# Sums of squares in a decoder step: adds on GpSimd in place of matmuls by ones

### What does this kernel compute?

```python
def rms_norm(x, g, eps=RMS_EPS):
    xf = x.astype(jnp.float32)
    y = xf * lax.rsqrt(jnp.mean(xf * xf, axis=-1, keepdims=True) + eps)
    return (y * g.astype(jnp.float32)).astype(x.dtype)

def swiglu(xn, w_gate, w_up, w_down):
    h = jax.nn.silu(jnp.einsum('bsd,df->bsf', xn, w_gate)) * jnp.einsum('bsd,df->bsf', xn, w_up)
    return jnp.einsum('bsf,fd->bsd', h, w_down)

for layer in range(DEPTH):
    ...
    hp = hp + swiglu(rms_norm(hp, ln_ffn[layer]), w_gate[layer], w_up[layer], w_down[layer])
    hs = hs + swiglu(rms_norm(hs, ln_ffn[layer]), w_gate[layer], w_up[layer], w_down[layer])
y_prompt = rms_norm(hp, ln_final)
y_sample = rms_norm(hs, ln_final)
```

### What does the change do?

In `sums`, which serves stages 0, 2 and 3, TensorE multiplies two tiles by ones and no longer eight: `sq[:, 0]`, into which GpSimd has added tiles 1 to 6, and `sq[:, 7]`. It waits for GpSimd's six adds of the stage ahead of the first, and for all eight squares ahead of the second. GpSimd gets a helper `squares_added(stage)`, called ahead of `hidden(0, j)`, at stage 1 in place of the adds that stood there, ahead of the two DMAs behind the pooling layer, and behind `hidden(1, j)`. Stage 1 now adds into `sq[:, 0]` too, and `ssq` is gone. The wait for the landing of the five outputs moves from ahead of `hidden(1, j)` to the end of GpSimd's queue.

```diff
--- before.py
+++ after.py
@@ -247,7 +247,6 @@
         band = placed("band", XM, [P, BAND])
         scaled_band = placed("scaled_band", XM + 2560, [P, BAND])
         pn = placed("pn", XM + 7680, [P, KD, HALO + HALO + T])
-        ssq = placed("ssq", XM + 8960, [P, OWN])
         rcols = placed("rcols", XM + 9568, [P, 2])
         rows24 = placed("rows24", XM + 9600, [P, COLS_B])
 
@@ -658,15 +657,20 @@
                     pool.wait_ge(hid_lo, n - 1)
                 tt(hid[:, j % 2, a:b], up[:, j % 2, a:b], rsilu[:, j % 2, a:b], ALU.mult).then_inc(hidden_done, 1)
 
+            def squares_added(stage):
+
+                a = HALO if stage >= 2 else 0
+                for dt in range(1, KD - 1):
+                    pool.wait_ge(xt_sq, KD * stage + dt + 1)
+                    if dt > 1:
+                        pool.wait_ge(squares_summed, (KD - 2) * stage + dt - 1)
+                    tt(sq[:, 0, a:OWN], sq[:, 0, a:OWN], sq[:, dt, a:OWN], ALU.add).then_inc(squares_summed, 1)
+
+            squares_added(0)
             for j in range(FT):
                 hidden(0, j)
 
-
-            for dt in range(1, KD - 1):
-                pool.wait_ge(xt_sq, KD + dt + 1)
-                if dt > 1:
-                    pool.wait_ge(squares_summed, dt - 1)
-                tt(ssq[:], sq[:, 0] if dt == 1 else ssq[:], sq[:, dt], ALU.add).then_inc(squares_summed, 1)
+            squares_added(1)
 
             pool.wait_ge(group_out, GROUP_AT[("down", 0, KD - 1)] + 1)
             pool.wait_ge(state_loaded, 16)
@@ -677,12 +681,13 @@
             for (o, n), lo in (((0, HALO), 0), ((2 * HALO, T), HALO)):
                 tt(pn[:, :, o:o + n], pn[:, :, o:o + n], rows24[:, lo:lo + n].unsqueeze(1).to_broadcast([P, KD, n]), ALU.mult).then_inc(last_rows, 1)
             pool.wait_ge(last_rows, 2)
+            squares_added(2)
             pool.dma_start(d["o_pool"][0], pn[:, :, HALO - STATE:HALO]).then_inc(outputs_stored, 16)
             pool.dma_start(d["o_pool"][1], pn[:, :, 2 * HALO + T - STATE:2 * HALO + T]).then_inc(outputs_stored, 16)
-            pool.wait_ge(outputs_stored, 16 * 5)
-
             for j in range(FT):
                 hidden(1, j)
+            squares_added(3)
+            pool.wait_ge(outputs_stored, 16 * 5)
 
 
         @block.scalar
@@ -1817,9 +1822,10 @@
                     pe.wait_ge(ffn_roots, stage)
                 else:
                     pe.wait_ge(*aux_read("pair3"))
-                for n, k in enumerate(range(KD)):
-                    pe.wait_ge(xt_sq, KD * stage + n + 1)
-                    r = mm(ps[:, 6, a:OWN], ones[:], sq[:, k, a:OWN], start=(n == 0), stop=(n == KD - 1))
+                pe.wait_ge(squares_summed, (KD - 2) * (stage + 1))
+                mm(ps[:, 6, a:OWN], ones[:], sq[:, 0, a:OWN], start=True, stop=False)
+                pe.wait_ge(xt_sq, KD * (stage + 1))
+                r = mm(ps[:, 6, a:OWN], ones[:], sq[:, KD - 1, a:OWN], start=False, stop=True)
                 r.then_inc(sums_done, 1)
 
             def bank_free(g):
@@ -1866,8 +1872,8 @@
 
             def token_sums():
 
-                pe.wait_ge(squares_summed, KD - 2)
-                src = (ssq[:], sq[:, KD - 1])
+                pe.wait_ge(squares_summed, 2 * (KD - 2))
+                src = (sq[:, 0], sq[:, KD - 1])
                 for last in range(2):
                     if last:
                         pe.wait_ge(xt_sq, 2 * KD)
```

### Where does the old version spend its time?

The page is one execution under the profiler, slowest core; times in us unless marked ns, Lnnn a source line. Parts: engine busy times, 40 slices in busy tenths (PEclk is TensorE's granted clock), DMA queues, the critical chain, the costliest instruction groups (busy, mean ns, idle before and its releaser), DMA issues.

```text
span 614.4 us, 11673 instructions; the slowest of 8 cores (606.2 to 614.4 us)
## 1 busy us (share of the span) xinstructions
PE 587.8 (96%) x4653; PEld 553.1 (90%) x4653; DVE 400.0 (65%) x621; ACT 321.2 (52%) x570; POOL 192.9 (31%) x192
## 2 busy tenths in 40 slices
PE   4899989999999999889999999999999999999996
PEld 4789888999899888667789999999998999999995
DVE  3843899754200022586588898888775699999862
ACT  3844110011422213458667777778565687777751
POOL 0310032000031002200002888883212388888000
PEclk9998989999999999999999999999998899999999
DMA  7943955712224300210478888899765498899701
GB/s 200 328 135 109 301 204 163 285 47 73 68 71 137 138 2 1 97 78 2 172 240 253 265 262 262 262 309 342 229 184 138 111 288 281 274 284 325 291 1 36
DMA packets 30341, 111.31 MB, mean 181 GB/s; under 512 B 4648, under 2 KB 6952, under 8 KB 29520
## 3 DMA queue, kind: packets, MB, share of 16 engines
q1 hardware_dynamic: 26288, 96.26, 49.2%
q0 software_dynamic: 2240, 13.82, 6.9%
q10 hardware_dynamic: 1760, 0.49, 0.4%
HBM read 104.57 MB, written 5.99 MB: 180 GB/s over the span
## 4 chain that ended last, share of the span: by engine, by line
PE 89%; DVE 3%; ACT 2%; DMA 2%; issue 2%; SPq 0%; DVEq 0%; ACTq 0%
PE ps L1507 34%; PE ps L1595 15%; PE ps L1506 13%; PE ps L1572 11%; PE ps L1539 3%; DMA wraw_two<-w_in 2%; DVE sm L1236 2%; PE ps L1702 1%; PE ps L1746 1%; PE ps L1509 1%; PE ps L1822 1%; PE ps L1864 1%; PE ps L1888 1%; PE ps L1770 1%; PE ps L1647 1%
## 5 line engine op out<-in xcount | busy, mean ns | idle before, releaser
L1507 PE MATMUL ps<-xm_b,chi 128*128 128x304 f32 (+1 forms) x704 | 172.8, 337 | 0.0
L1311 DVE TENSOR_TENSOR clo<-craw,chi 128x1024 fp32r<-128x1024 f32 (+1 forms) x122 | 166.2, 1371 | 2.9 <-ACT chi L883 2.8
L883 ACT ACTIVATE chi<-craw 128x1024 fp32r<-128x1024 f32 (+1 forms) x122 | 138.2, 1135 | 21.5 <-PE ps L1507 21.4
L1506 PE MATMUL ps<-xm_b,clo 128*128 128x152 f32 (+1 forms) x616 | 146.3, 237 | 0.0
L1507 PEld LDWEIGHTS ps<-xm_b,chi 128*128 128x128 f32 x704 | 127.2, 190 | 0.1
L1506 PEld LDWEIGHTS ps<-xm_b,clo 128*128 128x128 f32 x616 | 118.5, 192 | 0.0
L1595 PE MATMUL ps<-whi_two,xs 128*128 128x256 f32 x512 | 94.1, 283 | 0.0
L1507 PE MATMUL ps<-hm,chi 128*128 128x304 f32 (+1 forms) x352 | 86.2, 338 | 0.0
L1595 PEld LDWEIGHTS ps<-whi_two,xs 128*128 128x128 f32 x512 | 79.4, 188 | 4.8 <-issue 3.9
L648 POOL TENSOR_TENSOR gate<-gate,frstd 128x152 f32<-128x152 f32 (+1 forms) x44 | 65.2, 1482 | 49.3 <-DVE gate L1397 48.9
L1506 PE MATMUL ps<-hm,clo 128*128 128x152 f32 (+1 forms) x336 | 77.9, 232 | 0.0
(11 more groups left out here) (273 smaller groups left out, 926.5 us busy)
## 6 DMA issues: line engine op xcount, KB each, us to landing
craw<-w_gu SPq DMA_DIRECT2D x88, 512.0 KB, 5.0
craw<-w_down SPq DMA_DIRECT2D x32, 704.0 KB, 7.7
wraw_two<-w_in SPq DMA_DIRECT2D x18, 512.0 KB, 4.7
xraw<-x_all SPq DMA_DIRECT2D x8, 516.0 KB, 13.1
craw<-w_out SPq DMA_DIRECT2D x8, 512.0 KB, 5.4
wraw<-w_in SPq DMA_DIRECT2D x4, 512.0 KB, 17.7
cache<-win_k POOLq DMA_DIRECT2D x1, 2048.0 KB
o_win_k<-cache POOLq DMA_DIRECT2D x1, 2048.0 KB, 13.6
```

Source lines behind the costliest of these rows:

```text
L883: act.activation(chi_of(c)[:, 0:n], craw[c % RAW][:, 0:n], ACT.Copy).then_inc(chunk_hi, 1)
L1311: tt(clo[c % RAW][:, 0:n], craw[c % RAW][:, 0:n], chi_of(c)[:, 0:n].bitcast(F32), ALU.subtract).then_inc(chunk_lo, 1)
L1506: mm(bank[:, n:2 * n], w[1][:, tile], xk[:, 0], start=False, stop=False)
L1507: r = mm(bank[:, 0:2 * n].rearrange("p (s n) -> p s n", s=2), w[0][:, tile], xk, start=start, stop=stop)
```

### How fast was the old version?

| | us |
|---|---|
| median of 3 runs | 616.46 |
| the profiled execution | 616.19 |
| its span, core 3 (slowest) | 614.4 |
| its span, core 6 (shortest) | 606.2 |
| TensorE busy, core 3 | 587.8 (96%) |
| VectorE busy | 400.0 (65%) |
| ScalarE busy | 321.2 (52%) |
| GpSimd busy | 192.9 (31%) |

### What was expected?

TensorE, busy for 96% of the span on the longest core, was taken to bound the kernel. Gains of 1.37 + 1.40 + 0.35 = 3.1 us off 616.19 gave 613.1 us, range 611.0 to 616.2 us.

### Did it help?

Faster: a run takes 0.56% less time than it did.

The changed kernel took 613.13 us (median of 9 runs, 611.1 to 614.8) where the kernel before took 616.46 (median of 7 runs, 615.1 to 618.6); runs in which cores were slowed by a lower granted clock are left out, here and below. The ratio is 0.9944, 95% interval 0.9924 to 0.9964: 3.5 us less (2.2 to 4.7), within 2%. A second timing gave 0.9956 (0.9934 to 0.9979). The forecast was 613.1 us; that it came so near is luck. It was summed against a single execution of 616.19 us, the runs of before spread over 3.6 us, and the time up to the output projection differs by more than the gain from core to core. So the cores are read first, and then stretches.

A forecast was written before the change was run, and what follows sets the result against it.

The forecast's parts named there:

- Stage 0, the twelve pieces: First FFN's sum of squares: six of eight matmuls, 12 of 16 pieces, go from TensorE, saving 1.55 us.
- Stage 0, what comes back: First FFN: TensorE waits 0.18 us for the fourth weight chunk's low half, behind the root; net gain 1.37 us.
- the slack of 1.13 us: First FFN: time from VectorE finishing the fourth chunk's low half, 333.52, to TensorE wanting it, 334.65.
- Less: VectorE pays in stage 0: Rival: each first-FFN add costs VectorE 0.3 us, tile 7's square is late, nothing gained there: 614.4 us; chance 0.20.
- Stage 2: Second FFN's sum of squares: twelve pieces go, worth 1.40 us at the full clock if the clock's rise stays put.
- the upper end of 2.46: Second FFN: the twelve pieces at their own half-clock pace would be worth 2.46 us.
- The cover: Second FFN: GpSimd's last add ends at about 476.5, 2.8 us before TensorE comes to the sum.
- The rival with the clock: Rival: half clock ends 3.4 us earlier, or its rise moves with the work: 611.4 or 612.0 us; chance 0.15.
- The wait moved: Second FFN: waiting for the output DMAs' landing at GpSimd's queue end costs nothing, as GpSimd idled there for VectorE anyway.
- The end: Last sum of squares: its last two pieces need 0.38 us plus 0.1 wake-up, ending 0.35 us earlier.
- The table load: First FFN: a table load holds ScalarE from 328.91 to 330.19 ahead of the root, which gains 0.24 us at most.

The follow-up runs named there:

- table_in_gap: Changed kernel plus a one-column square root in ScalarE's last gap ahead of the output projection, to load the root's table early; ratio 0.9937 to the kernel before.
- the run with the early table: Changed kernel plus a one-column square root on ScalarE at the first output tile, to load the root's table early; ratio 0.9945 to the kernel before.

### Why was the prediction right, and where it wasn't?

**Stage 0, the twelve pieces.** Right: 1.55 us went, as the version with the table load in the gap shows by itself (1.57 with no wait left).

**Stage 0, what comes back.** Forecast 0.18 us, measured 0.48; this term of the sum was mis-sized. The mechanism was right in its place and its releaser, and the root gained 0.22 us where 0.24 was allowed. What failed is the slack of 1.13 us: the step read TensorE as wanting the low half at 334.49 + 0.16, at the second matmul of the piece. The wait stands ahead of the first, which starts at 334.49, so the slack is 334.49 - 333.52 = 0.97 and the wait 1.55 - 0.97 - 0.22 = 0.36 us. The rest, about 0.1 us, is a cost that the prediction gave only to the end: 0.05 us from VectorE's end (331.26) to TensorE's start (331.31), and a first step of 0.25 us instead of 0.16, where the weight load no longer runs ahead of its matmul. 0.36 + 0.05 + 0.09 = 0.50. With the wait gone in `table_in_gap`, all of it is gone.

**Less: VectorE pays in stage 0.** It didn't happen in the changed kernel. The last square started 1.03 us after VectorE's last pair of adds, as before (327.63 - 326.60 and 325.60 - 324.57), and TensorE waited for no square. That pair, before and after:

```profile
326.60 0.67 DVE L1415 TENSOR_TENSOR x<-ps,x 128x152 f32<-128x152 f32 x2
...
324.57 0.67 DVE L1420 TENSOR_TENSOR x<-ps,x 128x152 f32<-128x152 f32 x2
```

An add that meets L1316 starts, waits, and ends 0.36 us after it (314.26 + 1.02 against 314.92), beside the two reads of PSUM, as the reason against this rival said. The adds took 0.52 to 1.02 us, where 0.83 was taken. (The prediction's "about twice as slow" as VectorE holds only for adds that met VectorE: free ones took 0.47 and 0.52 us, VectorE's two-input L1381 of the same shapes 0.35 and 0.37.) The hold-up itself is real: 0.29 us in the run with the early table, and 0.25 in the second FFN of the changed kernel (L1381 at 469.27: 0.60 us, 0.35 at the other tiles), where nothing waits for it. The Trainium skill, SBUF — State Buffer, section "SBUF: two separate sides", has the lock last for the whole instruction of whichever comes first; these runs agree that VectorE is held, though for 0.29 us of an add recorded with 0.51.

**Stage 2.** Right at 1.40, with 1.44 at the same length of half clock; the upper end of 2.46 fell, as the rise didn't move with the work. On the cores with 10.2 us it came 13.6 to 14.2 us behind the first banded matmul before, among the last pieces of the sum, and 13.8 to 14.0 after, when the sum had ended. The cover was somewhat larger than reckoned (3.1 us left, 2.8 forecast), as a free add took 0.47 us and not 0.83. The rival with the clock was right only in that the length differs between cores by 3.4 us; 6.8 and 10.2 us occur before and after, and the 3.4 us are worth about 1.5 us, where 1.7 was taken. That a half clock could come in the output projection, as on core 6, was in no case of the prediction.

**The wait moved.** Costed at nothing, which is what it cost where it now stands; the reason was too weak, as its experiments show.

**The end.** Forecast 0.35 us, measured 0.28. The step gave the last two pieces 0.38 us, their pace in a row; behind a wait they took 0.50, again with a weight load that starts only when the wait ends (602.97, as the matmul). That is 0.12 us too little, of which some 0.05 were given back by a shorter wake-up than the 0.1 reckoned (602.92 to 602.97).

**The table load.** The prediction took 1.28 us in the earlier trace rows as fixed. The Trainium skill, ScalarE: Activation LUTs, section "What ACT_TABLE_LOAD costs", has 1.28 us for the load and 1.38 more for a drain. The first agrees with the row. The second isn't in this trace: ScalarE's instruction before the load ended at 326.86 and the root started at 328.18, 1.32 us for both, and the measurement decides.

### What carries over to other kernels?

Work taken off the engine that sets the time is worth its own pace only up to the slack of the next thing in line; read that slack to the first instruction that waits, and give each new wait of TensorE about 0.1 us more for its weight load. Ahead of moved work, ask what stands on the receiving queue: here six adds were free by 3 us of cover, and the same adds behind a wait for a small store cost 4 to 11 us where they had won 1.4. Where the gain is smaller than the scatter between cores, time the stretch and not the kernel.

### What was not expected of the hardware?

The two small output DMAs of the pooling layer take 6 to 16 us from issue to landing, with a wide spread between cores: 13.4 and 15.1 on the core shown of the changed kernel, 6.7 and 11.2 on its core 1, 12.0 and 13.1 on the core shown of before.

The half clock in stretch B lasted 6.8 or 10.2 us (once 3.4) where TensorE didn't wait there, and 13.65 to 20.5 us in nearly all cores where it waited. With slowed adds and with the wait ahead of `hidden(1, 0)`, B grew by more than TensorE's wait on every core (against 94.86, by 0.4 to 0.9 us and by 0.4 to 3.3 more); with the adds behind the wait it was -0.3 to 1.4.

Which length a core gets goes with the place at which the clock falls. In the nine profiled executions without such a wait, it fell 3.0 to 4.0 us behind the first banded matmul on all 26 cores with 10.2 us, 4.1 to 6.1 us behind it on all 45 with 6.8, and 6.2 on the one with 3.4. So the gain in B has to be read between cores of one length. What sets the place of the fall stays open, as does the spread of 299 to 311 us up to the output projection.
